# Opening of an eight-core hybrid decoder layer: x by rows no longer loaded, four key chunks ahead of the queries, queries as full-precision column tiles

## The chip, the cores and the metric

One Trainium2 chip, eight cores, one launch. Every core runs the same program on its own 64 of the 512 tokens, and on two tokens ahead of these (carried for the convolution of the last stage); all cores read the same weights. The metric is the device time of the slowest core in microseconds, the median of the runs shown.

## The reference

One decoder layer on x (512 tokens of 1024), float32:

```
a = rmsnorm(x, g_mix);  proj = a @ w_in
# eight forgetting-attention heads (FoX) and eight block-sparse ALiBi heads (MoBA), 64 wide
log_f = log_sigmoid(f_logit + b_forget);  c = cumsum(log_f)
FoX logit[t, s] = q_t . k_s / 8 + c[t] - c[s], causal, softmax, times v
MoBA logit[t, s] = q_t . k_s / 8 - slope * (t - s), causal (two blocks of 256: both are kept)
h = x + [rmsnorm(o_fox), rmsnorm(o_moba)] @ w_out
h = h + cross_attention(rmsnorm(h), rmsnorm(mem))      # 256 memory tokens, 4 heads
h = h + (silu(conv3(a w_g)) * (a w_u)) @ w_down        # a = rmsnorm(h), d_ff 2816
out = rmsnorm(h, g_final)
```

Every core computes keys and values of all 512 tokens for both head groups, and queries of its own 66 tokens only.

## The kernel before

**Stream.** All weights, x and mem reach the core as one stream of 512 KB chunks (128 partitions x 1024 floats), issued by SP in the order of `RING` into slots (`ring_slots`); a slot is loaded again when what it held has been cut (`split`) or used (`used`). The order begins with xT (x transposed, four chunks of two 128-feature slices) and w0, of which xT0, w0 and xT1 come as halves; then w1, the rows of x ("xs", four chunks, for the sums of squares), w2, w3, and so on. In group 0 (FoX) the weight chunks are three key chunks, four query chunks, the last key chunk and four value chunks; in group 1 (MoBA) four keys, four queries, four values. Small loads (`vec`, own tokens `h` and `xot`, constants `cst`) are issued between them.

**Precision.** TensorE multiplies float32 in two recorded passes per matmul, at full precision. Most products are instead taken as three single-pass matmuls of rounded operands (`mm3`): each operand is rounded by ScalarE into a high part (`round_w`, line 555) and VectorE subtracts that from the original for the low part (`cut_w`, line 561). Chunks in `DIRECT` are not cut and are multiplied in float32.

**Opening, group 0.** Sixteen matmuls on zeros start TensorE. Then, for each of the eight 128-feature slices k of x, as its high and low part come, two matmuls give the forget logits (lines 1666 and 1667, weights `wf` in a high and a low part) and three the first key chunk. Then key chunks 1 and 2 (24 matmuls of 512 columns each), the step `RX`, the queries, key chunk 3, and value tiles. ScalarE squares the rows of x with a row sum (line 775), and VectorE takes 1/sqrt by three Newton steps (`inv_rms`, from line 577) for all 512 tokens and the own ones, and copies them over a tile (`spread`, line 1123). `RX` turns that tile by TensorE (line 1569) and ScalarE copies it as `r_row`, by which VectorE scales the keys (`k_scale`, line 1141). The queries use `xot`, the own 66 tokens transposed and scaled by the gain: group 0 in float32 with all 66 tokens as output rows and 512 columns (`t_chunk`, line 1558); group 1 with two chunks cut and two in float32. VectorE scales them (`QS`), TensorE turns them (`QT`), and high and low parts are taken. The carried two tokens of all heads are scored together (line 1599); it is the first matmul of the scores.

**Order.** `first_steps` writes by hand the order of steps on TensorE (`PE_STEPS`) and on ScalarE and VectorE (`EW_STEPS`). Each engine runs its list in order, so an instruction that waits holds all behind it. A value tile (`V`, 24 matmuls of 256 columns) goes to one of three PSUM banks in turn and needs that the bank's former tile has been scaled. Behind group 0 and 1 come the memory keys and values, W_o, cross attention, the gated MLP (up stage in `own_rows`, line 1825: 64 own tokens twice, as two 64-row output tiles of 256 columns each) and W_down.

**POOL** clears tiles and makes the causal and ALiBi masks, for which it waits for `cst`.

Of the kernel before, what the change touches and what calls it, by code (L numbers as in the profile page):

```python
# [28 lines left out]
P = 128  # L29
# [7 lines left out]
NH = 8  # L37
# [28 lines left out]
KQ_ORDER = [[("K", 0), ("K", 1), ("K", 2)] + [("Q", j) for j in range(KT // 2)] + [("K", 3)],  # L66
# [16 lines left out]
DIRECT = {kq_chunk("Q", 0, j) for j in range(KT // 2)} | {kq_chunk("Q", 1, j) for j in (2, 3)} | \  # L83
# [27 lines left out]
HALVED = (("xT", 0), ("w", 0), ("xT", 1))  # L111


def pieces(e):

    return 2 if e[0] == "xT" or e == ("w", 0) else 1
# [3 lines left out]
SPLITS[0] = SPLITS[1] = SPLITS[2]  # L120
ROUNDS = SPLITS
X_PIECE = [1, 3, 4, 5] + [SPLITS[RPOS[("xT", k // 2)]] - 1 + k % 2 for k in range(4, KT)]
W0_PIECE = [2, 6]
SQUARED = [sum(e[0] in ("xs", "ms") for e in RING[:r + 1]) for r in range(NRING)]
# [9 lines left out]
FIRST_OF = {kind: e for e, (kind, _) in OPENING.items()}  # L134

# [8 lines left out]
def ring_slots():  # L144
# [4 lines left out]
    for r, e in enumerate(RING):  # L149
        for s in range(n, n + OPENING.get(e, ("", 0))[1]):  # L150
            free[s], n = -1, s + 1
        s = min(free, key=lambda s: (free[s], s)) if r >= RPOS[("w", MEMV0)] else r % RAW
# [5 lines left out]
        if SLOT_KIND[s] == "T":  # L158
            del free[s]
# [53 lines left out]
def first_steps():  # L213
# [7 lines left out]
    seen = RPOS[("w", 2)]  # L221
# [37 lines left out]
    def group(g, tail):  # L259
        c0 = W_IN * g  # L260
        S, T, Y = (lambda t: ("S", 5 * g + t)), (lambda t: ("T", 5 * g + t)), (lambda p: ("Y", NPAIR * g + p))
        if g == 0:
            pe.extend([("K", 0, 1), ("K", 0, 2), ("RX",)] + [("Q", 0, j) for j in range(KT // 2)])
            ew.extend([("RX",), ("K", 0, 0), ("K", 0, 1), ("KL", 0, 0), ("KL", 0, 1)])
            cut_chunk(kq_chunk("K", 0, 3))
            ew.append(("K", 0, 2))
            cut_chunk(W_IN - 4)
            ew.append(("KL", 0, 2))
            cut_chunk(W_IN - 3)
            ew.extend([("C0",), ("QS", 0), ("C1",)])  # L270
            unit(("K", 0, 3))
        else:
            for p in range(NPAIR):
# [5 lines left out]
                cut_after(c0 + p)  # L279
# [3 lines left out]
            pe.extend([("Q", g, j) for j in range(KT // 2)])  # L283
# [4 lines left out]
        if g == 0:  # L288
            ew.append(("C2",))
        unit(("QT", g))  # L290
        if g == 0:
            ew.append(("C3",))
# [4 lines left out]
        for n in range(2 * NT - 1):  # L297
# [9 lines left out]
            if (g, n) == (0, 2):  # L307
                ew.append(("XO",))
# [20 lines left out]
def hymba_layer(nc, stream, own, own_t, small, const, g_final, out):  # L329
    with ExitStack() as ctx:  # L330
# [20 lines left out]
        xot = sb("xot", [P, KT, TOK])  # L351
        a1_h, a1_l = sb("a1_h", [P, KT, TOK], F32R), sb("a1_l", [P, KT, TOK], F32R)
# [3 lines left out]
        y_sq, y_acc = xot[:, 1, :], xot[:, 2:4, :]  # L356

        CLOW, CPACK = 32, 48
        ZLOW = 32
# [16 lines left out]
        with ExitStack() as early:  # L376
            wf = early.enter_context(nc.sbuf_tensor("wf", [P, KT, ZLOW + NH], F32R))
# [10 lines left out]
        r_q = sb("r_q", [P, 1])  # L388
        r_x = sb("r_x", [P, 1])
# [23 lines left out]
        with in_turn() as sbt:  # L413
            sel = sbt("sel", [P, 528 + CPACK - 16], F32R)
            r_row = sbt("r_row", [P, SEQ + MEM])
        with in_turn() as sbt:
# [51 lines left out]
        zeroed, sel_ready, wf_hi, wf_lo = sem("zeroed"), sem("sel_ready"), sem("wf_hi"), sem("wf_lo")  # L468
        xo_scaled, xo_hi, xo_lo = sem("xo_scaled"), sem("xo_hi"), sem("xo_lo")
# [41 lines left out]
        def cut_slot(c):  # L511

            n = CUT_SLOT[c]
            return (w_h[:, n, :], w_l[:, n, :]) if n < HL else (w_h2[:, n - HL, :], w_l2[:, n - HL, :])

# [101 lines left out]
        def _(sp):  # L617
            sp.dma_start(vec[:, :], small).then_inc(vec_landed, 16)
            for r in range(NRING):
                if BEFORE[r] is not None:  # L620
                    if RING[BEFORE[r]][0] in ("xs", "ms"):
                        sp.wait_ge(squared, SQUARED[BEFORE[r]])
                    elif CUT[BEFORE[r]]:
                        sp.wait_ge(split, SPLITS[BEFORE[r]])
                    else:
# [19 lines left out]
                if RING[r] in HALVED:  # L645
                    for e, n in ((0, 0), (1, 0), (0, 1), (2, 0), (2, 1), (1, 1)) if r == 0 else ():
# [5 lines left out]
                if RING[r] == ("xs", 2):  # L652
                    sp.dma_start(h[0:TOK, :], own).then_inc(own_landed, 16)
                if RING[r] == ("xs", 3):
                    sp.dma_start(xot[:, :, :], own_t).then_inc(ownt_landed, 16)
                    sp.dma_start(cst[:, :], const).then_inc(const_landed, 16)
# [7 lines left out]
        def _(pool):  # L664

            for t in (wf, c_hl, q_h, q_l, qc):
# [7 lines left out]
            pool.wait_ge(const_landed, 16)  # L674
# [66 lines left out]
        def _(act):  # L741
            act.wait_ge(vec_landed, 16)
            act.wait_ge(zeroed, 1)
            nc.scalar.activation(wf[:, :, 0:NH], vec[:, V_WF:V_WF + KT * NH].rearrange("p (k n) -> p k n", n=NH),
                                 ACT.Copy).then_inc(wf_hi, 1)

            def round_xt(i):
                r = RPOS[("xT", i)]
                for j in range(2):
# [7 lines left out]
                    if k in (0, 3):  # L757
                        round_w0(k // 3)

            def round_w0(n):  # L760
                if n:
                    entry_landed(act, 1)
                else:
                    act.wait_ge(half_landed[1], 16)
                part_ = slice(512 * n, 512 * (n + 1))
                nc.scalar.activation(cut_slot(0)[0][:, part_], entry(1)[:, part_], ACT.Copy).then_inc(rounded, 1)

            def square_rows(name, i):
# [3 lines left out]
                s = S_X if name == "xs" else S_MEM  # L772
# [1233 lines left out]
```

## Time and profile before

| | us |
|---|---|
| median of 2 runs (319.52 and 321.41) | 320.47 |
| profiled execution | 320.11 |
| its span on the slowest core (core 5) | 318.3 |
| spans of the eight cores | 315.1 to 318.3 |
| TensorE busy / VectorE / ScalarE / POOL | 303.8 / 195.1 / 168.6 / 32.4 |
| loaded | 76.33 MB, mean 240 GB/s |

The page is one execution, recorded on the slowest core; views of other cores of the same execution are also used. Times in a core's rows run from its first instruction. A matmul's record lasts longer than the interval to the next one, since matmuls are pipelined: the pace is read from starts, or from the number of weight loads (PEld) in a stretch. The granted clock is 1.00 at 2.4 GHz and 0.50 at 1.2 GHz.

### The profile page before, as it was taken

Reading aid. Unit: us, or ns where it says so; the run is one execution under the profiler, and the core shown is the slowest. Engines: PE = TensorE matmul, PEld = TensorE weight load, DVE = VectorE, ACT = ScalarE, POOL = GpSimd, SP = SyncE. Lnnn points to the kernel's source line nnn. Section 1 sums busy time; section 2 is a strip of 40 time slices with the busy share of each in tenths; the row PEclk is TensorE's granted clock in tenths of the full one; section 3 lists DMA queues with packets and bytes.
Section 4 is the critical chain, followed back from the end, with each engine's and each line's share of the span. In section 5 each row is a group of like instructions: output and inputs, shape, how many; then the busy total and the mean of one; then the engine's idle time right before and its main releaser. Section 6 shows DMA issues by size and latency. Waiting matters only on the chain.

```text
span 318.3 us, 5275 instructions; the slowest of 8 cores (315.1 to 318.3 us)
## 1 busy us (share of the span) xinstructions
PE 303.8 (95%) x1995; PEld 230.0 (72%) x1995; DVE 195.1 (61%) x398; ACT 168.6 (53%) x306; POOL 32.4 (10%) x53
## 2 busy tenths in 40 slices
PE   7599999999999999999999999999989999999991
PEld 6378479898877589999997595898445665666650
DVE  2454577755477747456679768876937776662125
ACT  3567356536463415344547755666659877752012
POOL 3004930010010102402210000000000000000000
PEclk9789999999999999999999999999999999999998
DMA  6999993331633191009995998999999999999951
GB/s 130 317 323 339 315 298 126 132 134 62 203 132 132 46 299 56 0 25 326 326 342 217 271 339 279 274 300 335 278 346 342 343 329 286 333 350 339 341 194 34
DMA packets 21574, 76.33 MB, mean 240 GB/s; under 512 B 2411, under 2 KB 2539, under 8 KB 21549
## 3 DMA queue, kind: packets, MB, share of 16 engines
q1 hardware_dynamic: 21469, 75.73, 72.7%
q0 software_dynamic: 80, 0.26, 0.3%
q8 instruction: 16, 0.26, 0.3%
q14 instruction: 9, 0.07, 0.1%
HBM read 75.72 MB, written 0.26 MB: 239 GB/s over the span
## 4 chain that ended last, share of the span: by engine, by line
PE 83%; DMA 9%; DVE 4%; ACT 2%; SPq 1%; issue 0%; ACTq 0%
PE bank L1525 22%; PE bank L1526 21%; PE bank L1527 21%; DMA more<-stream 6%; PE bank L1825 6%; PE bank L1558 5%; PE bank L1569 3%; DMA raw<-stream 3%; DVE w_l L561 2%; PE bank L1631 2%; PE bank L1894 1%; PE bank L1666 1%; PE bank L1667 1%; PE bank L1600 1%; PE bank L1599 1%; ACT y_f L913 1%
## 5 line engine op out<-in xcount | busy, mean ns | idle before, releaser
L561 DVE TENSOR_TENSOR w_l<-raw,w_h 128x1024 fp32r<-128x1024 f32 x37 | 44.8, 1222 | 12.7 <-ACT w_h L555 12.7
L555 ACT ACTIVATE w_h<-raw 128x1024 fp32r<-128x1024 f32 x37 | 38.3, 1049 | 5.7 <-PE bank L1527 5.4
L1525 PE MATMUL bank<-w_h,a_l 128*66 128x512 f32 x94 | 38.7, 412 | 1.4 <-DVE a_l L1317 1.2
L1526 PE MATMUL bank<-w_l,a_h 128*66 128x512 f32 x94 | 37.0, 393 | 0.0
L1527 PE MATMUL bank<-w_h,a_h 128*66 128x512 f32 x94 | 36.9, 393 | 0.0
L1525 PE MATMUL bank<-w_h,x_l 128*128 128x256 f32 x128 | 36.7, 287 | 0.0
L1527 PE MATMUL bank<-w_h,x_h 128*128 128x256 f32 x128 | 35.9, 281 | 0.0
L1526 PE MATMUL bank<-w_l,x_h 128*128 128x256 f32 x128 | 35.9, 281 | 0.0
L561 DVE TENSOR_TENSOR w_l<-more,w_h 128x1024 fp32r<-128x1024 f32 x24 | 29.0, 1218 | 3.7 <-ACT w_h L555 3.7
L1525 PE MATMUL bank<-x_h,w_l 128*128 128x512 f32 x64 | 26.6, 415 | 0.0
L555 ACT ACTIVATE w_h<-more 128x1024 fp32r<-128x1024 f32 x24 | 24.8, 1050 | 1.9 <-PE bank L1527 1.9
L1526 PE MATMUL bank<-x_l,w_h 128*128 128x512 f32 x64 | 25.8, 403 | 0.0
L1527 PE MATMUL bank<-x_h,w_h 128*128 128x512 f32 x64 | 25.7, 402 | 0.0
L1525 PEld LDWEIGHTS bank<-w_h,x_l 128*128 128x128 f32 x128 | 24.1, 189 | 0.8 <-issue 0.3
L1526 PEld LDWEIGHTS bank<-w_l,x_h 128*128 128x128 f32 x128 | 24.1, 189 | 0.6 <-issue 0.2
L1527 PEld LDWEIGHTS bank<-w_h,x_h 128*128 128x128 f32 x128 | 24.1, 188 | 0.0
L1525 PEld LDWEIGHTS bank<-w_h,a_l 128*66 128x66 f32 x94 | 12.9, 137 | 10.9 <-DVE a_l L1317 2.2
L1527 PEld LDWEIGHTS bank<-w_h,a_h 128*66 128x66 f32 x94 | 12.8, 136 | 9.0
L1526 PEld LDWEIGHTS bank<-w_l,a_h 128*66 128x66 f32 x94 | 12.9, 137 | 7.9 <-issue 0.9
L1525 PE MATMUL bank<-m_h,w_l 128*128 128x256 f32 x64 | 18.4, 288 | 0.0
L1525 PE MATMUL bank<-w_h,m_l 128*128 128x256 f32 x64 | 18.3, 286 | 0.0
L797 ACT ACTIVATE pr<-lg,minima 128x512 f32<-128x512 f32 (+1 forms) x10 | 7.2, 724 | 20.8 <-DVE minima L1167 20.8
(256 smaller groups left out, 654.5 us busy)
## 6 DMA issues: line engine op xcount, KB each, us to landing
raw<-stream SPq DMA_DIRECT2D x57, 512.0 KB, 9.1
more<-stream SPq DMA_DIRECT2D x47, 512.0 KB, 11.9
more_f<-stream SPq DMA_DIRECT2D x12, 512.0 KB, 12.3
more_m<-stream SPq DMA_DIRECT2D x10, 512.0 KB, 15.7
more_t<-stream SPq DMA_DIRECT2D x4, 512.0 KB, 7.3
k_s<-stream SPq DMA_DIRECT2D x4, 512.0 KB, 11.5
raw<-stream SPq DMA_DIRECT2D x6, 256.0 KB, 7.9
lg<-stream SPq DMA_DIRECT2D x3, 512.0 KB, 17.9
```

The source lines that it names most:

```text
L555: nc.scalar.activation(cut_slot(c)[0], entry(r), ACT.Copy).then_inc(rounded, 1)
L561: nc.vector.tensor_tensor(o_l, entry(r), o_h.bitcast(F32), ALU.subtract).then_inc(split, 1)
L797: nc.scalar.activation(pr[0:rows, t % 2, :], lg[0:rows, t % 2, :], ACT.Exp, scale=-1.0, bias=minima[0:rows, t:t + 1], accum_out=sums[0:row ...
L913: ins = nc.scalar.activation(o[:, k, :], b[:, e * TOK:(e + 1) * TOK], ACT.Copy, scale=col(gain + k))
L1525: nc.tensor.matmul(o, sl, mh, start=start, stop=False)
L1526: nc.tensor.matmul(o, sh, ml, start=False, stop=False)
L1527: return nc.tensor.matmul(o, sh, mh, start=False, stop=stop)
L1558: last = nc.tensor.matmul(o, a_f[:, k, :], w[:, j, :], start=k == first, stop=k == end - 1)
L1569: return nc.tensor.transpose(o, src, ident[0:rows, 0:rows])
L1599: nc.tensor.matmul(both, carried_of(qc, j), k_l[:, j, :], start=first, stop=False)
L1631: last = nc.tensor.matmul(YB[hh * HD:(hh + 1) * HD, 0:TOK], v_f[:, k, p * P + hh * HD:p * P + (hh + 1) * HD], pt[:, n % 2, k, hh * TOK:(hh ...
L1825: ins = nc.tensor.matmul(o[a * OWN:(a + 1) * OWN, 0:256], own(k), w[:, j, a * 256:(a + 1) * 256], start=k == first, stop=k == last_k)
```

## The change

x by rows is not loaded any more. ScalarE squares the chunks of xT, VectorE adds the four results and their two halves, and four matmuls with a column of ones, put inside key chunk 2, sum over the features into a PSUM column (`ones_col`). Key chunk 1 joins chunk 0 in the loop over x's slices (`first_keys`), and four more matmuls on zeros stand behind the first slice. The forget logits use float32 weights times the gain and the raw xT, in four 32-row output tiles. Key chunks 2 and 3 come next, then the queries; the turn of the reciprocals stands inside key chunk 3. VectorE cuts key chunk 3 and value chunk 8 ahead of the Newton steps, and value chunk 9 behind them. Queries of both groups are float32, first the own 64 tokens in two 64-row tiles of 256 columns, then the two carried tokens in four 32-row tiles of 128 columns. All four query chunks of group 1 are in `DIRECT`. The first six stream entries go to slots that only later stages use otherwise. The constants come in three loads, of which nine columns are issued ahead of x.

```diff
-KQ_ORDER = [[("K", 0), ("K", 1), ("K", 2)] + [("Q", j) for j in range(KT // 2)] + [("K", 3)],
+KQ_ORDER = [[("K", p) for p in range(NPAIR)] + [("Q", j) for j in range(KT // 2)],
...
-DIRECT = {kq_chunk("Q", 0, j) for j in range(KT // 2)} | {kq_chunk("Q", 1, j) for j in (2, 3)} | \
+DIRECT = {kq_chunk("Q", 0, j) for j in range(KT // 2)} | {kq_chunk("Q", 1, j) for j in range(KT // 2)} | \
...
-    k3 = kq_chunk("K", 0, 3)
-    order = [("xT", 0), ("w", 0)] + [("xT", i) for i in range(1, 4)] + \
-            [("w", 1), ("xs", 0), ("xs", 1), ("w", 2), ("xs", 2), ("xs", 3), ("w", 3), ("w", 4), ("w", k3)]
-    for c in [c for c in range(5, NW) if c != k3]:
+    order = [("xT", 0), ("w", 0), ("xT", 1), ("w", 1), ("xT", 2), ("xT", 3), ("w", 2), ("w", 3)]
+    for c in range(4, NW):
...
+M0, V0 = SLOT_KIND.index("M"), SLOT_KIND.index("V")
+EARLY = [M0, V0, M0 + 1, V0 + 1, M0 + 2, M0 + 3]
...
-            pe.extend([("K", 0, 1), ("K", 0, 2), ("RX",)] + [("Q", 0, j) for j in range(KT // 2)])
-            ew.extend([("RX",), ("K", 0, 0), ("K", 0, 1), ("KL", 0, 0), ("KL", 0, 1)])
...
+            pe.extend([("K", 0, 2), ("K", 0, 3)] + [("Q", 0)])
+            ew.extend([("RX",), ("K", 0, 0), ("K", 0, 1), ("KL", 0, 0), ("KL", 0, 1), ("K", 0, 2), ("C0",), ("K", 0, 3),
+                       ("C1",), ("KL", 0, 2), ("KL", 0, 3), ("QS", 0), ("C2",)])
...
             sp.dma_start(vec[:, :], small).then_inc(vec_landed, 16)
+            sp.dma_start(cst[:, P:137], const[:, P:137]).then_inc(pos_landed, 16)
...
-                    for e, n in ((0, 0), (1, 0), (0, 1), (2, 0), (2, 1), (1, 1)) if r == 0 else ():
+                    for e, n in ((0, 0), (1, 0), (0, 1), (2, 0), (3, 0), (2, 1), (1, 1), (3, 1)) if r == 0 else ():
...
             for i in range(4):
                 round_xt(i)
-            round_w(act, 1)
-            square_rows("xs", 0)
-            square_rows("xs", 1)
+            square_x(0)
+            square_x(1)
             round_w(act, 2)
-            square_rows("xs", 2)
+            square_x(2)
+            square_x(3)
             act.wait_ge(own_landed, 16)
...
-            square_rows("xs", 3)
-            act.wait_ge(z_done, 1)
-            nc.scalar.activation(fz[1], YB[ZLOW:ZLOW + NH, :], ACT.Copy).then_inc(z_low, 1)
-            act.wait_ge(const_landed, 16)
+            round_w(act, 3)
+            round_w(act, W_IN - 4)
+            round_w(act, W_IN - 3)
+            act.wait_ge(const_landed, 32)
...
             for i in range(4):
                 cut_xt(i)
-            cut_w(dve, 1)
+            add_square(1)
             cut_w(dve, 2)
-            dve.wait_ge(squared, NT)
+            add_square(2)
+            add_square(3)
+            dve.wait_ge(x_added, 3)
+            nc.vector.tensor_tensor(pr[:, 0, :], pr[:, 0, :], pr[:, 1, :], ALU.add).then_inc(x_added, 1)
+            cut_w(dve, 3)
+            cut_w(dve, W_IN - 4)
+            dve.wait_ge(x_summed, 1)
+            dve.wait_ge(cleared, 1)
+            nc.vector.tensor_copy(ss[:, S_X, 0:NT], PT[1][:, 0:NT]).then_inc(cleared, 1)
+            dve.wait_ge(cleared, 2)
             dve.wait_ge(own_squared, 1)
             inv_rms(dve, S_X, ss[:, S_X, 0:NT + 1], P, NT + 1, D)
             spread(S_X, NT)
...
+            cut_w(dve, W_IN - 3)
...
+                    if (c, k) == (NPAIR - 2, 3):
+                        pe.wait_ge(ones_made, 1)
+                        pe.wait_ge(x_added, 4)
+                        for i in range(NT):
+                            last = nc.tensor.matmul(PT[1][:, i:i + 1], pr[:, 0, i * P:(i + 1) * P], ones_col,
+                                                    start=True, stop=True)
+                        last.then_inc(x_summed, 1)
+                    if (c, k) == (NPAIR - 1, 2):
+                        pe.wait_ge(const_landed, 32)
+                        turn_r(NT, 1)
...
+            def queries(g):
...
+                for j in range(KT // 2):
+                    chunk_ready(pe, kq_chunk("Q", g, j))
+                    w = entry(RPOS[("w", kq_chunk("Q", g, j))])
+                    for e in range(2):
+                        k = 2 * j + e
+                        for a in range(2):
+                            nc.tensor.matmul(SC[1][a * OWN:(a + 1) * OWN, 0:256], xot[:, k, 0:OWN],
+                                             w[:, 512 * e + 256 * a:512 * e + 256 * (a + 1)], start=k == 0, stop=k == KT - 1)
+                for j in range(KT // 2):
+                    w = entry(RPOS[("w", kq_chunk("Q", g, j))])
+                    for e in range(2):
+                        k = 2 * j + e
+                        for q in range(NPAIR):
+                            last = nc.tensor.matmul(SC[1][32 * q:32 * q + CARRY, 256:384], xot[:, k, OWN:TOK],
+                                                    w[:, 512 * e + P * q:512 * e + P * (q + 1)], start=k == 0, stop=k == KT - 1)
+                    last.then_inc(used, 1)
...
+            def forget_logits(n):
+                pe.wait_ge(wf_gained, 1)
+                for q in range(4):
+                    k = 4 * n + q
+                    last = nc.tensor.matmul(YB[32 * q:32 * q + NH, :], wf[:, k, :],
+                                            entry(RPOS[("xT", k // 2)])[:, (k % 2) * SEQ:(k % 2 + 1) * SEQ],
+                                            start=n == 0, stop=n == 1)
+                last.then_inc(z_done, 1)
...
+            first_keys(0, 0)
+            for _ in range(4):
+                nc.tensor.matmul(PJ[2][:, :], c_hl[:, 0:P], c_hl[:, :], start=True, stop=True)
+            for k in range(1, 3):
+                first_keys(0, k)
+            for k in range(3):
+                first_keys(1, k)
+            for k in range(3, KT):
+                first_keys(0, k)
+                if k % 4 == 3:
+                    forget_logits(k // 4)
+                first_keys(1, k)
```

## Rows read from the trace of the kernel before

**Rows 1.** The page: TensorE's busy time; POOL's busy tenths in 40 slices.
```profile
PE 303.8 (95%) x1995; PEld 230.0 (72%) x1995; DVE 195.1 (61%) x398; ACT 168.6 (53%) x306; POOL 32.4 (10%) x53
...
POOL 3004930010010102402210000000000000000000
```

**Rows 2.** Waits of TensorE, core 5: us in total, times, longest.
```profile
PE bank L1666 <- DVE x_l L1099: 3.5, 2, 2.3
```

**Rows 3.** Spans and mean granted clock, two of the eight cores.
```profile
core 0: 316.9 us, clock 0.996
...
core 5: 318.3 us, clock 0.985
```

**Rows 4.** Timeline of TensorE, core 0: start, us, operation [idle before <-releaser].
```profile
31.96 0.63 PE L1569 MATMUL bank<-cst,k_s 128*128 128x128 f32 x4 [0.74 <-DVE k_s L1123]
...
54.49 0.41 PE L1599 MATMUL bank<-k_l,qc 128*48 128x512 f32 x1 [0.40 <-issue]
```

**Rows 5.** Timeline of TensorE, core 5, the same two places.
```profile
33.78 0.60 PE L1569 MATMUL bank<-cst,k_s 128*128 128x128 f32 x4
...
55.52 0.40 PE L1599 MATMUL bank<-k_l,qc 128*48 128x512 f32 x1
```

**Rows 6.** Windows, core 5: stretch, length, busy and instructions, PEclk, DMA share, GB/s.
```profile
120.00:139.00 19.00, 19.00 (x164) 18.23 (x163) 9.41 (x23) 8.00 (x16) 5.63 (x9) 1.00 0.03 10
```

**Rows 7.** Timeline of VectorE, core 0: first Newton step, a slow one, spread.
```profile
28.20 0.17 DVE L577 TENSOR_SCALAR ms<-ss 128x5 f32<-128x5 f32 x1 [3.55 <-ACT raw L775]
...
29.09 0.47 DVE L604 SCALAR_TENSOR_TENSOR rs<-rm,rs 128x5 f32<-128x5 f32 x1
...
31.39 0.43 DVE L1123 COPY k_s<-rs 128x512 f32<-128x512 f32 x1
```

**Rows 8.** Loads of line 651, core 0: issued 15.2 (xs3), 18.1 (w4), to landing.
```profile
L651 SPq DMA_DIRECT2D raw<-stream x1: 387/387/387, 15.2 to 15.2; - x1
DMA to landing us min/median/max: 11.8/11.8/11.8
...
L651 SPq DMA_DIRECT2D raw<-stream x1: 328/328/328, 18.1 to 18.1; - x1
DMA to landing us min/median/max: 13.2/13.2/13.2
```

**Rows 9.** The same, core 5: issues at 17.8 (w3) and 18.5 (w4).
```profile
L651 SPq DMA_DIRECT2D raw<-stream x2: 514/565/616, 17.8 to 18.5; - x2
DMA to landing us min/median/max: 11.5/12.0/12.5
```

**Rows 10.** Windows, core 5: queries 0, keys 1-2, value tile, up, queries 1.
```profile
34.21:41.09 6.88, 6.88 (x19) 2.27 (x18) 4.47 (x6) 3.89 (x6) 6.76 (x5) 1.00 0.88 280
22.58:33.77 11.19, 11.19 (x49) 8.96 (x48) 5.23 (x16) 5.78 (x10) 5.32 (x4) 1.00 1.01 340
46.68:49.51 2.83, 2.83 (x25) 2.83 (x24) 0.94 (x2) 2.80 (x4) 0.00 (x0) 1.00 0.97 345
240.20:243.80 3.60, 3.60 (x33) 2.21 (x32) 2.95 (x3) 3.60 (x5) 0.00 (x0) 1.00 1.00 346
103.35:109.54 6.19, 6.19 (x22) 2.77 (x22) 4.31 (x7) 3.54 (x6) 1.46 (x2) 1.00 0.01 3
```

**Rows 11.** Timeline of TensorE, core 5: sixteen short passes in two tiles.
```profile
71.87 0.69 PE L1631 MATMUL bank<-pt,v_f 128*64 128x66 f32 x16
```

**Rows 12.** The page, groups of instructions: the cut of a chunk and its rounding.
```profile
L561 DVE TENSOR_TENSOR w_l<-raw,w_h 128x1024 fp32r<-128x1024 f32 x37 | 44.8, 1222 | 12.7 <-ACT w_h L555 12.7
L555 ACT ACTIVATE w_h<-raw 128x1024 fp32r<-128x1024 f32 x37 | 38.3, 1049 | 5.7 <-PE bank L1527 5.4
```

**Rows 13.** Windows, core 5, around its first waits: columns as in Rows 6.
```profile
8.20:11.70 3.50, 1.21 (x6) 0.72 (x5) 0.75 (x1) 0.84 (x2) 0.00 (x0) 1.00 0.95 287
11.70:18.50 6.80, 5.60 (x14) 3.51 (x14) 5.36 (x8) 5.87 (x9) 0.00 (x0) 0.50 0.99 350
```

**Rows 14.** Window, core 2, around its first wait.
```profile
9.50:15.30 5.80, 3.40 (x15) 2.30 (x15) 3.32 (x5) 3.97 (x7) 0.00 (x0) 1.00 1.03 338
```

More of the change, by code:

```diff
@@ L110 @@
 CUT = [e[0] in ("xT", "mT") or e[0] == "w" and e[1] not in DIRECT for e in RING]
[L111 removed]
+HALVED = (("xT", 0), ("w", 0), ("xT", 1), ("w", 1))
 def pieces(e):
[L116 removed]
+    return 2 if e[0] == "xT" or e in HALVED else 1
 SPLITS = [sum(cut * pieces(e) for e, cut in zip(RING[:r + 1], CUT)) for r in range(NRING)]
[L120 removed]
+SPLITS[0] = SPLITS[1] = SPLITS[2] = SPLITS[3]
 ROUNDS = SPLITS
[L122 to L124 removed]
+X_PIECE = [1, 3, 4, 6] + [SPLITS[RPOS[("xT", k // 2)]] - 1 + k % 2 for k in range(4, KT)]
+W_PIECE = [[2, 7], [5, 8]]
+WITH_X = {0: [(0, 0)], 2: [(1, 0)], 3: [(0, 1), (1, 1)]}
+SQUARED = [sum(e[0] == "ms" for e in RING[:r + 1]) for r in range(NRING)]
 RAW = 8
@@ L151, in ring_slots @@
             free[s], n = -1, s + 1
-        s = min(free, key=lambda s: (free[s], s)) if r >= RPOS[("w", MEMV0)] else r % RAW
+        if r < len(EARLY):
+            s = EARLY[r]
+        elif r < RPOS[("w", MEMV0)]:
+            s = (r - len(EARLY)) % RAW
+        else:
+            s = min(free, key=lambda s: (free[s], s))
         before.append(last.get(s))
@@ L282, in group @@
             ew.append(("MS",))
-            pe.extend([("Q", g, j) for j in range(KT // 2)])
+            pe.append(("Q", g))
             cut_after(c0 + 4)
@@ L415, in hymba_layer @@
             r_row = sbt("r_row", [P, SEQ + MEM])
+            wf = r_row[:, 0:KT * NH].rearrange("p (k n) -> p k n", n=NH)
         with in_turn() as sbt:
@@ L1644, in unit @@
                 elif s[0] == "QT":
-                    pe.wait_ge(const_landed, 16)
+                    pe.wait_ge(const_landed, 32)
                     pe.wait_ge(q_ready, s[1] + 1)
-                    for p in range(NPAIR):
-                        last = turn(o[:, p * TOK:(p + 1) * TOK], q_tok[0:TOK, p * P:(p + 1) * P], TOK)
+                    for p in range(3):
+                        last = turn(o[:, p * P:(p + 1) * P], q_tok[:, p * P:(p + 1) * P], P)
                 elif s[0] == "V":
@@ L1665, in _, with first_keys @@
+            def first_keys(c, k):
+                wh, wl = w_view(c, "F")
+                o, half = PJ[c][:, :], k // (KT // 2)
+                pe.wait_ge(rounded, max(X_PIECE[k], W_PIECE[c][half]))
+                nc.tensor.matmul(o, wh[:, k, :], x_h[:, k, :], start=k == 0, stop=False)
                 pe.wait_ge(split, X_PIECE[k])
-                nc.tensor.matmul(YB[0:ZLOW + NH, :], wf[:, k, :], x_l[:, k, :], start=k == 0, stop=False)
-                last = nc.tensor.matmul(YB[0:ZLOW + NH, :], wf[:, k, :], x_h[:, k, :], start=False, stop=k == KT - 1)
+                nc.tensor.matmul(o, wh[:, k, :], x_l[:, k, :], start=False, stop=False)
+                pe.wait_ge(split, W_PIECE[c][half])
+                last = nc.tensor.matmul(o, wl[:, k, :], x_h[:, k, :], start=False, stop=k == KT - 1)
```

212 lines of the change are left out of this document (115 added, 97 removed).

## The prediction

> **What bounds the kernel now.** I read the page first: TensorE is busy for 303.8 of 318.3 us [rows 1]. That is not yet a bound, so I read what it waits for [rows 2]: the longest wait on the list, 3.5 us in two pieces, is for x at the start. Past that it hardly waits, so a core ends when TensorE has come through the opening, plus a fixed remainder. Two cores show it. The first matmul of the carried scores (line 1599) starts at 54.49 us on core 0 and at 55.52 on core 5 [rows 4, 5]; their spans are 316.9 and 318.3 [rows 3]; the remainders are 262.4 and 262.8. Whatever moves line 1599 moves the end, if the loads follow. They do: from 120 to 139 us the queues move 10 GB/s [rows 6], because every slot is full and waits for TensorE, so the late stream starts earlier or later with it.
>
> The opening has a second chain, which ends last on core 0. There TensorE waits 0.74 us ahead of the turned reciprocals, as that row's bracket says [rows 4]. The Newton steps that make them begin at 28.20 us, released by a square on ScalarE, and the spread copy ends at 31.39 + 0.43 = 31.8 [rows 7]. That square needs the last rows of x, whose load, issued at 15.2, landed 11.8 us later, at 27.0 [rows 8]. So today the Newton steps start when the queue has delivered that load. On core 5 TensorE itself is late (33.78 us) [rows 5], after its start waits and a slow clock.
>
> **The change, part by part.** The sum runs against the profiled execution: 320.11 us, which is 318.3 of span and 1.8 around it, 0.4 under the median of the runs shown.
>
> *Queries.* Before, group 0 takes 6.88 us and group 1 takes 6.19, the first and the last row of [rows 10]. After, each has 32 recorded passes of 256 columns in two tiles of 64 output rows. The up stage runs exactly that shape: 32 passes in 3.60 us, the fourth row of [rows 10], two passes side by side. New are 64 passes of 128 columns for the carried rows, in four tiles. No row shows four tiles. A whole-array pass of 512 columns takes 6.88 / 16 = 0.43 us, so 128 columns take 0.107: one after the other 6.9 us, two abreast 3.4, four abreast 1.7. The nearest row, 16 short passes in two tiles, spans 0.69 us [rows 11], so even short passes pair up. As many run abreast there as output tiles fit; I take four, 1.7, and keep 6.9 as the other end. Queries: 5.3 us, so −1.6 in group 0 and −0.9 in group 1.
>
> The Trainium skill (TensorEngine Tiling (Array Packing), Tiling Modes) lists four tiles of 128×32 and says that a change of tiling mode drains TensorE. By the first the sum stays as it is. By the second it grows: the up stage's 16 pairs at 0.215 are 3.44 of its 3.60 us, so entering the tiles cost 0.16 there, and four new entries (two groups of forget logits, two of carried rows) would make it 0.6 more, an estimate. No run here shows four tiles.
>
> *Forget logits.* Sixteen passes at the key pitch, 11.19 / 48 = 0.233 us by the second row of [rows 10], make 3.7 us; after, 16 passes of 0.43 four abreast make 1.7. That is −2.0 (bounds −2.0 and, one after the other, +3.2).
>
> *Added on TensorE.* Four one-column matmuls sum the squares inside key chunk 2; the nearest row is the four 128x128 transposes, 0.63 us [rows 4]; each such matmul has two passes, so +0.9 (0.6 to 1.3). Turning three query tiles instead of four costs +0.1 a group. Four more warm-up matmuls lie in a wait for x; uncovered they cost 0.9.
>
> *Loads.* The four loads of x rows (2 MB) go. But nothing waits for fewer bytes in the opening, as Q and V chunks move up in the same queue. Ahead of x now goes a small load of constants: one issue, +0.4 us on every landing (0 to 0.8). Chunk 1 is moved in front of x's second half; the matmuls of two keys per x piece are there to fill that wait, and I count nothing.
>
> *Squares.* They now come from the transposed x: four squares on ScalarE as before, and three adds of a chunk's size and one half on VectorE, 3.5 × 1.22 = 4.3 us [rows 12]. They run while VectorE waits for loads. Uncovered, they would come on top of the next step.
>
> *The Newton steps move, and this decides.* VectorE's program puts two chunk cuts ahead of them, key chunk 3 and value chunk 8, and value chunk 8 stands after the four Q chunks in the queue. Counting KB up to its end: 96.5 and 4.5 of small tables, 2048 in halves, nine full chunks, 264 + 264 own tokens and 360 constants, 7645. Before, the load with exactly 7645 KB up to its end is the one issued at 18.1 on core 0, landing 13.2 us later, at 31.3; on core 5 it lands at 18.5 + 12.5 = 31.0 [rows 8, 9]. The gate of the Newton steps was 5992 KB and becomes 7645. Core 0, in us:
> - chunk 8 landed 31.3 + 0.4 = 31.7
> - ScalarE rounds it, 1.05, and VectorE cuts it, 1.22 [rows 12]: 34.0
> - copy of the sums, 0.2 by the short operations of [rows 7]: 34.2
> - Newton steps and spread: 3.6 before, with POOL's mask work beside them (its busy slices 3 to 5, from 24 us) [rows 1]; three of the steps took 0.47 instead of 0.17, one of them in [rows 7]. POOL waited for the constants, which now come first, so 2.7 (bounds 2.7 and 3.6): 36.9
> - turned reciprocals, 0.5: 37.4
> - the last five slices of key chunk 3, 15 × 0.233 = 3.5: 40.9
> - queries 5.3: 46.2
> - three value tiles, each 2.83 by the third row of [rows 10], and the turned queries, 0.3: 55.0, the first carried score.
>
> Before it was 54.49: +0.5. Core 5 likewise, from 31.4: 54.7 against 55.52, −0.8. The ends: 55.0 + 262.4 and 54.7 + 262.8, less 0.8 from group 1's queries (−0.9 + 0.1): 316.6 and 316.7. With 1.8 around it that is 318.5, if the clock holds.
>
> *What is queued behind.* After the spread VectorE still has the cut of chunk 9, four key scalings, their low parts and the forget logits, now with two adds more (0.7 each, by the half-chunk price of [rows 12]); the scan has moved ahead of the first value tile's scaling. I count that at nothing, as the turned queries come 9 us after the spread; if not covered, TensorE waits at the third value tile. ScalarE's r_row copy waits behind five tiny copies. SP no longer waits in its first 14 ring loads. In group 1 one value chunk's load now waits for the queries' end; its first use comes some 13 us later, after several tiles, so nothing. Two cuts fewer there lie beside TensorE.
>
> *The clock.* TensorE reaches its place in key chunk 3 at about 33: what core 0 had done at 31.2, less 2.0, plus nine key matmuls (2.1), the sums (0.9) and up to 1 for later x. It then stands until 36.9, four microseconds. Core 5 was nearly idle between 8.2 and 11.7 (1.21 of 3.50 busy), and the granted clock was then 0.50, the 1.2 GHz level, for 6.8 us [rows 13]; core 2 stood 2.4 of 5.8 us and kept 1.00 [rows 14]. A slow stretch of 6.8 us costs at most 3.4. Bounds 0 and 3.4; a wait of four is longer than either, so I take 2.2. **Sum:** 320.7 in the profiled execution, 321.0 for the median, +0.2%.
>
> **Rivals.**
> - *The gate doesn't decide* (chunk 8 lands before the squares are summed, so TensorE stays the bound). For it: on core 5 TensorE came after the Newton steps. Against it: the byte count. Then core 5 keeps −2.0 − 1.6 + 0.9 + 0.4 = −2.3 at line 1599 and −0.8 later: 320.1 − 3.1 = 317.0. If the second key also filled the 3.5 us of start waits, 313.5.
> - *Column tiles one after the other* (slower). Place: the carried rows, twice. Price: 6.9 instead of 1.7 each, +10.4, so 331.4. It decides, past 326.9, from 0.073 us a pass (0.027 four abreast, 0.107 alone): 128 passes × 0.046 = 5.9 over the forecast. For it: four tiles are nowhere in the trace. Against it: [rows 11]. Two abreast gives +3.4: 324.4.
> - *The change doesn't free the opening:* the removed 2 MB are replaced at once by Q and V chunks. That is my forecast.
>
> **How the numbers follow.** About 2% (6.4 us) is what a measurement of this kernel can tell from no change, so the limits are 314.1 and 326.9. Forecast 321.0, its own range 318.5 (clock holds) to 323.5 (clock at its worst, Newton 3.6): chance 0.67. Gate not deciding: 0.20, of which 0.05 below 314. Two abreast 0.06; one after the other 0.05; an unseen longer chain 0.02. So faster 0.05, within 0.88, slower 0.07. The range 317.0 to 324.5 leaves out about half of the second case and the slow tails, 0.18.
>
> **What would show it.** VectorE's first Newton step (line 577) some 5 us later than 28.20, directly after a cut released by the landing of a chunk; TensorE idle for about 4 us inside key chunk 3, ahead of the transposes of the spread; a granted clock of 0.5 after it on some cores; the 16 + 64 + 32 passes of the new lines at 0.11 us for a round of four; line 1599 near 55 us. I am wrong if the Newton steps start by 30, if TensorE has no gap there, or if line 1599 comes by 52.

## The result, and the profile after

The changed kernel takes 330.89 us (median of 11 runs) against 319.17 for the kernel before (median of 10 on the same chip): ratio 1.034, 95% interval 1.031 to 1.038, slower by 3.4%. The forecast was 321.0, no change. In some executions, of the kernel before too, one die is granted a lower clock and the time is some per cent longer; the ratios leave these out. The profiled execution took 330.13 us; the longest span is core 1's, 328.3.

The views below are of the changed kernel. The first is the list of spans and granted clocks, two of the eight cores; it answers [rows 3].

```profile
core 0: 323.3 us, clock 0.983
core 1: 328.3 us, clock 0.972
```

TensorE is busy for 306.1 us, against 303.8 in [rows 1], so the 10 us by which the longest span grew are not added work. Next, what TensorE of core 1 waits for (us in total, times, longest), which answers [rows 2]: a wait of 6.7 us that the kernel before did not have. Line 1293 is VectorE's scaling of the queries, line 1659 the matmul that turns them.

```profile
PE bank L1659 <- DVE q_tok L1293: 7.5, 2, 6.7
```

The timeline around it on core 1 (start, us, operation, count; in brackets idle time before it and its releaser), one engine after the other: TensorE, ScalarE, VectorE. Lines 1647 and 1654 are group 1's queries, own and carried tokens.

```profile
104.58 3.62 PE L1647 MATMUL bank<-raw,xot 128*64 128x256 f32 x32
108.14 1.93 PE L1654 MATMUL bank<-raw,xot 128*2 128x128 f32 x64
119.83 0.87 PE L1659 MATMUL bank<-cst,q_tok 128*128 128x128 f32 x3 [6.71 <-DVE q_tok L1293]
...
114.12 1.06 ACT L576 ACTIVATE w_h<-raw 128x1024 fp32r<-128x1024 f32 x1 [12.47 <-DMA raw<-stream]
...
115.28 1.23 DVE L582 TENSOR_TENSOR w_l<-raw,w_h 128x1024 fp32r<-128x1024 f32 x1 [10.52 <-ACT w_h L576]
116.42 0.68 DVE L1175 TENSOR_TENSOR k_s<-bank,r_row 128x512 f32<-128x512 f32 x1
117.80 0.69 DVE L1164 TENSOR_TENSOR k_l<-k_s,k_h 128x512 fp32r<-128x512 f32 x1 [0.70 <-ACT k_h L890]
...
118.94 0.48 DVE L1292 TENSOR_SCALAR q_tok<-bank,r_q 128x256 f32<-128x256 f32 x1
119.34 0.34 DVE L1293 TENSOR_SCALAR q_tok<-bank,r_qc 128x128 f32<-128x128 f32 x1
```

Read it backwards. TensorE's turn waits for the query scaling, though the queries' matmuls end at 110. VectorE stood for 10.5 us at a cut (line 582), and behind that cut its program has the last key's scaling (line 1175), its low part (line 1164) and only then the queries. The cut waited for ScalarE's rounding (line 576), and that for a load. The chunk is value chunk 23, group 1's last. Its load, from the rows of line 675 (SyncE):

```profile
L675 SPq DMA_DIRECT2D raw<-stream x1: 328/328/328, 108.8 to 108.8; - x1
...
DMA to landing us min/median/max: 5.3/5.3/5.3
```

It is issued at 108.8 us, inside the queries: its slot is the one of group 1's first query chunk. In the kernel before, that query chunk was cut, and its slot became free with the cut: the row of value chunk 23's load there, on core 5, has it issued 18 us earlier.

```profile
L651 SPq DMA_DIRECT2D raw<-stream x1: 328/328/328, 90.6 to 90.6; - x1
...
DMA to landing us min/median/max: 3.8/3.8/3.8
```

Now the query chunk is multiplied directly and stays in its slot until its carried passes are through (line 1654).

The load is late, and the change has also moved its cut forward. In the kernel before, the cut of chunk 23 stood behind the query scaling. Core 5 there, VectorE's query scaling (line 1237) and the cut (line 561), then TensorE's turn, which waits for nothing:

```profile
109.74 0.75 DVE L1237 TENSOR_SCALAR q_tok<-bank,r_q 66x512 f32<-66x512 f32 x1 [0.74 <-PE bank L1558]
110.41 1.21 DVE L561 TENSOR_TENSOR w_l<-raw,w_h 128x1024 fp32r<-128x1024 f32 x1
...
112.36 0.41 PE L1569 MATMUL bank<-cst,q_tok 66*128 66x66 f32 x4
```

The order of cuts is made by rule: at the last key of group 1 a line of `first_steps` (`if p >= 2`) cuts the chunk that is next to use that key's place in the cut buffers. Before, that was value chunk 21. Since two query chunks are not cut any more, each later cut moved up by two places, and the same line now cuts value chunk 23.

All cores stand ahead of the turned queries, for 5.1 to 6.7 us, 5.8 in the mean. And the stand has an echo. Windows of core 1 (stretch, length, busy us and instructions of TensorE, weight loads, VectorE, ScalarE, POOL, then granted clock, DMA share, GB/s):

```profile
108.00:112.00 4.00, 4.00 (x83) 3.58 (x81) 0.00 (x0) 0.00 (x0) 0.00 (x0) 1.00 0.13 37
112.00:116.00 4.00, 1.11 (x10) 0.91 (x8) 0.72 (x1) 1.06 (x1) 0.00 (x0) 0.95 1.00 326
116.00:120.00 4.00, 0.17 (x1) 0.21 (x2) 3.30 (x10) 1.22 (x3) 0.62 (x2) 0.50 0.93 278
120.00:124.00 4.00, 4.00 (x20) 4.00 (x20) 1.27 (x6) 0.89 (x4) 0.00 (x0) 0.50 1.01 330
124.00:128.00 4.00, 4.00 (x21) 3.15 (x21) 0.48 (x1) 0.24 (x1) 0.00 (x0) 0.77 0.52 214
```

While TensorE stands, its granted clock falls to 0.50, the 1.2 GHz level, and it works at that until past 124: 20 matmuls in four microseconds where the value tile of [rows 10] has 24 in 2.83.

The opening, on which the forecast was built, came out nearer to it. The same core's timeline, to be laid beside [rows 4, 7]:

```profile
29.48 0.95 PE L1595 MATMUL bank<-y_f,pr 128*128 128x1 f32 x8
36.44 0.63 PE L1659 MATMUL bank<-cst,k_s 128*128 128x128 f32 x4 [1.02 <-DVE k_s L1157]
40.50 3.67 PE L1647 MATMUL bank<-raw,xot 128*64 128x256 f32 x32
44.10 1.93 PE L1654 MATMUL bank<-raw,xot 128*2 128x128 f32 x64
49.85 0.52 PE L1659 MATMUL bank<-cst,q_tok 128*128 128x128 f32 x3 [0.79 <-DVE q_tok L1293]
53.94 0.39 PE L1581 MATMUL bank<-w_h,x_l 128*128 128x256 f32 x1 [0.72 <-DVE v_f L1311]
56.89 0.40 PE L1689 MATMUL bank<-k_l,qc 128*48 128x512 f32 x1
...
32.26 1.22 DVE L582 TENSOR_TENSOR w_l<-more,w_h 128x1024 fp32r<-128x1024 f32 x1 [5.12 <-ACT w_h L576]
33.59 0.17 DVE L598 TENSOR_SCALAR ms<-ss 128x5 f32<-128x5 f32 x1
35.87 0.43 DVE L1157 COPY k_s<-rs 128x512 f32<-128x512 f32 x1
```

The Newton steps (line 598) begin at 33.6, directly behind the cut of value chunk 8. The first carried score (now line 1689) comes at 56.9 on core 1 and at 54.0 on core 0; the mean of the cores is 55.9, against 53.8 before.

### The profile page after: what moved, and what is told of

Same layout as the page of the kernel before. It is cut to its first block, busy times and chain, and to the rows that moved or that the text cites. A ratio compares the mean times of both kernels' runs of the same rounds, so it can differ in the third digit from the quotient of the medians.

```text
span 328.3 us, 5620 instructions; the slowest of 8 cores (323.3 to 328.3 us)
## 1 busy us (share of the span) xinstructions
PE 306.1 (93%) x2161; PEld 235.3 (72%) x2161; DVE 197.9 (60%) x408; ACT 167.6 (51%) x306; POOL 32.9 (10%) x52
## 4 chain that ended last, share of the span: by engine, by line
PE 68%; DMA 13%; DVE 7%; ACT 4%; SPq 4%; issue 3%; DVEq 0%; ACTq 0%
PE bank L1581 18%; PE bank L1582 17%; PE bank L1583 17%; DMA raw<-stream 8%; PE bank L1936 6%; DMA more<-stream 6%; PE bank L1659 3%; DVE w_l L582 2%; SPq L675 2%; PE bank L1624 2%; PE bank L1721 2%; SPq L672 1%; PE bank L1647 1%; PE bank L2005 1%; DVE k_s L1175 1%
## 5 line engine op out<-in xcount | busy, mean ns | idle before, releaser
L582 DVE TENSOR_TENSOR w_l<-raw,w_h 128x1024 fp32r<-128x1024 f32 x31 | 37.3, 1216 | 14.1 <-ACT w_h L576 14.1
L582 DVE TENSOR_TENSOR w_l<-more,w_h 128x1024 fp32r<-128x1024 f32 x27 | 32.7, 1220 | 12.9 <-ACT w_h L576 12.9
L576 ACT ACTIVATE w_h<-raw 128x1024 fp32r<-128x1024 f32 x31 | 32.0, 1049 | 15.5 <-DMA raw<-stream 12.5
L1581 PE MATMUL bank<-w_h,a_l 128*66 128x512 f32 x90 | 37.1, 412 | 1.4 <-DVE a_l L1372 1.2
L576 ACT ACTIVATE w_h<-more 128x1024 fp32r<-128x1024 f32 x27 | 28.1, 1051 | 8.8 <-DMA more<-stream 7.1
L1581 PEld LDWEIGHTS bank<-w_h,a_l 128*66 128x66 f32 x90 | 12.3, 137 | 10.6 <-DVE a_l L1372 2.2
L1581 PE MATMUL bank<-x_h,w_l 128*128 128x512 f32 x48 | 19.4, 404 | 0.0
L1583 PE MATMUL bank<-x_h,w_h 128*128 128x512 f32 x48 | 19.0, 395 | 0.0
L1582 PE MATMUL bank<-x_l,w_h 128*128 128x512 f32 x48 | 18.9, 394 | 0.0
L1583 PE MATMUL bank<-m_h,w_h 128*128 128x256 f32 x64 | 18.0, 281 | 0.0
L1582 PE MATMUL bank<-m_l,w_h 128*128 128x256 f32 x64 | 18.0, 281 | 0.0
```

Source lines behind the costliest of these rows:

```text
L576: nc.scalar.activation(cut_slot(c)[0], entry(r), ACT.Copy).then_inc(rounded, 1)
L582: nc.vector.tensor_tensor(o_l, entry(r), o_h.bitcast(F32), ALU.subtract).then_inc(split, 1)
L1581: nc.tensor.matmul(o, sl, mh, start=start, stop=False)
L1582: nc.tensor.matmul(o, sh, ml, start=False, stop=False)
L1583: return nc.tensor.matmul(o, sh, mh, start=False, stop=stop)
```

## The experiments

Means over the cores are taken from the traces of one execution each; ratios are against the kernel before on the same chip.

**The cut behind the turned queries.** One line of the order. The change has added a cut behind the turned queries, which finds chunk 23 already cut; without the earlier cut it is that line which cuts it. All else is as changed.

```diff
-                if p >= 2:
+                if p == 2:
                     cut_after(c0 + p)
```

> In the changed kernel TensorE stands 5.3 to 6.8 us ahead of the turned queries of group 1, and its clock is at 0.5 for some microseconds behind that. Theory QUEUE: VectorE's scaling of these queries stands in its program behind the cut of value chunk 23 (the last of group 1), and that chunk is loaded into the slot of the first query chunk, which is held until the queries are nearly done. Here only this cut moves, to behind the turned queries. QUEUE expects: the gap falls to under 1 us on every core, no stretch at 0.5 near 112 to 124 us, and 330.9 - 6.0 (mean gap) - 2.4 (clock) = 322 to 323 us. Rival OPENING: the loss is made in the opening, where the first carried score stands at 55.9 us on the mean of the cores against 53.8 before, and the late chunk would be waited for one or two tiles further on: 328 us or more, and a gap of 4 us or more at a value tile.

Measured: 322.81 us, ratio 1.008 (1.006 to 1.011). The same place on core 1:

```profile
107.37 1.93 PE L1654 MATMUL bank<-raw,xot 128*2 128x128 f32 x64
112.18 0.49 PE L1659 MATMUL bank<-cst,q_tok 128*128 128x128 f32 x3
...
109.37 0.48 DVE L1292 TENSOR_SCALAR q_tok<-bank,r_q 128x256 f32<-128x256 f32 x1 [2.73 <-PE bank L1654]
114.72 1.22 DVE L582 TENSOR_TENSOR w_l<-raw,w_h 128x1024 fp32r<-128x1024 f32 x1
```

The queries are scaled as soon as TensorE has them, the turn waits for nothing, the cut of chunk 23 comes at 114.7 without anybody waiting. On all eight cores the gap is gone and the granted clock is 1.00 from 104 to 128 us. The ratio fell by 0.026, 8.4 us. QUEUE holds. OPENING, which expected 328 or more, falls; what is left over the kernel before is 2.9 us, 322.81 against 319.92.

**Carried passes first.** The order of cuts as changed, but a query chunk is released after its own passes, with the carried ones in front.

```diff
                 for j in range(KT // 2):
...
-                        for a in range(2):
+                        for q in range(NPAIR):
...
                 for j in range(KT // 2):
...
-                        for q in range(NPAIR):
+                        for a in range(2):
...
                     last.then_inc(used, 1)
```

> The changed kernel with its order of cuts, but in the queries the 64 passes of the carried tokens stand ahead of the 32 of the own tokens, and each query chunk is released as its own passes end. The first chunk's slot is then released after 1.93 + 3.6/4 = 2.8 us instead of 3.6 + 1.93/4 = 4.1. QUEUE expects the load of value chunk 23, and with it VectorE's scaling of the queries, 1.3 us earlier: gap ahead of the turned queries of group 1 shorter by 1.3, time 329.6 (328.9 to 330.3). OPENING, or any theory in which the queries' own work or another transfer holds the scaling: gap and time unchanged, 330.9.

Measured: 329.65 us, ratio 1.029 (1.026 to 1.033). Mean gap over the cores 4.5 us instead of 5.8. Core 1:

```profile
105.38 1.93 PE L1647 MATMUL bank<-raw,xot 128*2 128x128 f32 x64
107.24 3.67 PE L1654 MATMUL bank<-raw,xot 128*64 128x256 f32 x32
119.09 0.87 PE L1659 MATMUL bank<-cst,q_tok 128*128 128x128 f32 x3 [5.14 <-DVE q_tok L1293]
```

In the mean the gap follows the release of the slot by the 1.3 us that it was moved. It scatters: seven cores have it shorter, by 0.6 to 2.5 us, and core 5 has it longer by 0.4. The intervals of the two ratios overlap, so the time alone would not carry it.

**Work in the gap.**

```diff
+                    for _ in range(22 if s[1] == 1 else 0):
+                        nc.tensor.matmul(o[:, :], x_h[:, 0, 0:P], x_h[:, 0, :], start=True, stop=True)
                     pe.wait_ge(q_ready, s[1] + 1)
```

> The changed kernel with 22 additional matmuls of 512 columns (22 x 0.233 = 5.1 us) in the gap ahead of the turned queries of group 1; their results are overwritten by the transposes. Theory CLOCK (part of QUEUE): the half-speed stretch behind the gap comes from TensorE standing still, so with work in the gap the granted clock stays at 1.00 from 108 to 130 us, and the time falls by 2.2 to 2.6, to about 328.5; the turned queries come when they came before. Rival: the clock falls for another reason, or the extra matmuls come in the way: 330.9 or more.

Measured: 327.9 us (three executions), ratio 1.026 (1.021 to 1.030). Core 1, the windows that were at half speed:

```profile
116.00:120.00 4.00, 4.00 (x31) 3.60 (x31) 2.32 (x9) 1.15 (x5) 0.58 (x2) 1.00 0.98 307
120.00:124.00 4.00, 4.00 (x28) 3.17 (x27) 1.64 (x3) 0.59 (x1) 0.00 (x0) 1.00 0.98 325
```

The granted clock stays at 1.00 from 104 to 128 us on all eight cores. Matmuls whose results are dropped lower the ratio by 0.009, 2.8 us; the intervals just part (1.031 to 1.038 as changed). The price can be read on TensorE itself: from the turned queries to the turn of the next reciprocals, the step `RM`, the same instructions take 9.4 to 10.6 us as changed, 10.0 in the mean, and 8.0 on every core here. CLOCK holds: 5.8 us are the gap itself, and the slow work behind it is 2.0 by these starts and 2.8 by the ratios.

**Newton steps first.** On top of the first experiment, the forecast's gate of the opening is taken away.

```diff
             cut_w(dve, 3)
-            cut_w(dve, W_IN - 4)
             dve.wait_ge(x_summed, 1)
...
               .then_inc(xo_scaled, 1)
+            cut_w(dve, W_IN - 4)
             cut_w(dve, W_IN - 3)
```

> As a1_cut23_behind, and VectorE's Newton steps also stand ahead of the cut of value chunk 8. Theory GATE (the prediction's): that cut's load gates the opening. It expects Newton to start at 30 to 31 us instead of 31.7 to 33.8, no gap of TensorE inside key chunk 3 (1.0 to 2.5 us now), and the first carried score 1 to 2.5 us earlier: 320 to 321 us against 322.5 of a1. Rival SCALAR CHAIN: ScalarE's copy of the reciprocals (r_row) stands behind the rounding of value chunk 9, three copies of selectors and three of logits, and would come at 39 us all the same; the scaled keys and queries then come no earlier, the gap moves from key chunk 3 to the turned queries, and the first carried score and the time stay as in a1, 322 to 323.

Measured: 322.06 us, ratio 1.007 (1.005 to 1.010), not to be told from the first experiment. The first carried score comes at 56.3 in the mean, as there (56.2). Core 3:

```profile
28.88 0.17 DVE L598 TENSOR_SCALAR ms<-ss 128x5 f32<-128x5 f32 x1
40.57 1.29 DVE L1175 TENSOR_TENSOR k_s<-bank,r_row 128x512 f32<-128x512 f32 x2 [4.26 <-ACT r_row L866]
...
32.45 1.06 ACT L576 ACTIVATE w_h<-more 128x1024 fp32r<-128x1024 f32 x1 [7.92 <-DMA more<-stream]
33.99 1.06 ACT L576 ACTIVATE w_h<-more 128x1024 fp32r<-128x1024 f32 x1 [0.48 <-DMA more<-stream]
34.96 1.96 ACT L843 ACTIVATE sel<-cst 32x528 fp32r<-32x528 f32 x3
39.87 0.60 ACT L866 ACTIVATE r_row<-bank 128x512 f32<-128x512 f32 x1
...
50.43 0.52 PE L1659 MATMUL bank<-cst,q_tok 128*128 128x128 f32 x3 [4.36 <-DVE q_tok L1293]
```

The Newton steps start at 29.8 in the mean instead of 33.4, and the gap in key chunk 3 is gone on every core; but ScalarE, which waits for the same two value chunks, copies the reciprocals on core 3 only at 39.9 (38.4 in the mean, 38.6 in the first experiment), VectorE stands for them, and TensorE stands 4.4 us at the turned queries instead (none to 4.5 on the cores, 2.2 in the mean). SCALAR CHAIN holds; the gate that I forecast is real, and behind it stands a second one.

**ScalarE's and VectorE's order.** On top of the first experiment, ScalarE's three selector copies (line 843 above) go behind the third key, VectorE's query scaling ahead of `C1` (the forget logits' minimum), the scan (`C2`) behind the first value tile's scaling. One of the four places of the edit:

```diff
-                       ("C1",), ("KL", 0, 2), ("KL", 0, 3), ("QS", 0), ("C2",)])
+                       ("QS", 0), ("C1",), ("KL", 0, 2), ("KL", 0, 3)])
```

> As a1_cut23_behind, with three orders of the opening changed: ScalarE's three copies of selectors (1.96 us) stand behind the third key's rounding instead of ahead of its copy of the reciprocals, VectorE scales the queries ahead of the forget logits' minimum, and its scan stands behind the first value tile's scaling. The loads are as in a1. Theory SCALAR CHAIN: from the landing of value chunk 9 (about 33 us) the chain is ScalarE's rounding, its copies, the reciprocals' copy, VectorE's key scaling, its scaling of the queries, the turned queries. It expects the reciprocals' copy 2 us earlier (36.5 to 37 us), no waits of 0.3 to 0.9 us at the turned queries and the third value tile, and the first carried score 1 to 1.5 us earlier than a1's 56.2: 321.0 to 322 us. GATE alone (Newton behind the cut of chunk 8) expects the waits to stay: 322.8.

Measured: 323.78 us, ratio 1.006 (1.004 to 1.008), the same as the first experiment within the intervals; the first carried score at 56.6 in the mean. The waits at the turned queries and value tiles are gone on all cores, but TensorE still stood up to 4.3 us at the gate. Neither gate was worth a measurable time while the other stood: this expectation of 1 to 1.5 us missed. Both reorderings together, with the loads as they were, have not been run.

**Value chunks ahead of the query chunks.** What both gates wait for is the landing of value chunks 8 and 9. On top of the first experiment:

```diff
-    order = [..., ("w", 2), ("w", 3)]
-    for c in range(4, NW):
+    order = [..., ("w", 2), ("w", 3), ("w", W_IN - 4), ("w", W_IN - 3)]
+    for c in [c for c in range(4, NW) if c not in (W_IN - 4, W_IN - 3)]:
```

> As a1_cut23_behind, but value chunks 8 and 9 stand ahead of group 0's four query chunks in the stream, so that they land some 5 to 6 us earlier (about 26 and 27 us); the engines' orders are as in a1. Theory GATE with SCALAR CHAIN: Newton starts when TensorE has summed the squares (29 to 30.5 us), TensorE has no gap inside key chunk 3, and the reciprocals' copy comes right after the turn, at about 35; then scaled queries and the first carried score come 2.5 to 3.5 us earlier than a1's 56.2, and the time is 319.5 to 320.5. Rival TENSOR: TensorE itself is the bound of the opening, so that only the gap in key chunk 3 goes (0.6 to 3.1 us) and query chunks, landing later, are waited for in its place: 322 or more.

Measured: 320.48 us, ratio 0.995 (0.992 to 0.998). Core 1, ScalarE's second value chunk and copy of the reciprocals, TensorE's turn and turned queries:

```profile
26.59 1.06 ACT L576 ACTIVATE w_h<-raw 128x1024 fp32r<-128x1024 f32 x1 [0.46 <-DMA raw<-stream]
34.35 0.60 ACT L866 ACTIVATE r_row<-bank 128x512 f32<-128x512 f32 x1 [1.39 <-PE bank L1659]
...
33.71 0.60 PE L1659 MATMUL bank<-cst,k_s 128*128 128x128 f32 x4
46.15 0.49 PE L1659 MATMUL bank<-cst,q_tok 128*128 128x128 f32 x3
```

Chunk 9 is rounded at 26.6 instead of 32.7 on this core in the first experiment; neither turn has a wait ahead of it, on any core, and the first carried score comes at 53.0 in the mean, 3.2 earlier than in the first experiment.

**Both.** The last two experiments together.

> b1_values_first and the orders of b0_order together. If the opening is one chain from landing to first carried score (GATE with SCALAR CHAIN), TensorE is left without a wait between key chunk 1 and the first carried score, which then comes at 35.0 (turn's place in key chunk 3) + 4.0 + 5.5 + 2.9 + 0.3 + 5.7 = 53.4 or earlier, 3 to 4 us ahead of a1: 318.5 to 319.5 us, the time of the kernel before. If the gains of b0 and b1 are the same gain, it equals b1.

Measured: 320.9 us, ratio 0.997 (0.995 to 1.000), first carried score 52.9: the same gain as the chunks' order alone.

**The small constants behind x.**

```diff
-            sp.dma_start(cst[:, P:137], const[:, P:137]).then_inc(pos_landed, 16)
...
                 if RING[r] == ("xT", 3):
+                    sp.dma_start(cst[:, P:137], const[:, P:137]).then_inc(pos_landed, 16)
```

> b2_values_first_order, but the small load of nine columns of constants is issued behind the fourth chunk of transposed x instead of ahead of the first. The prediction took this load as 0.4 us (0 to 0.8) on every landing. Theory ISSUE: each load issued earlier holds the next by one issue, 0.46 us, so the first matmul on x and the first carried score come 0.4 us earlier, and the time falls by 0.4 against b2. Rival: the first landings are set by the load of the small tables and scatter from core to core by more than that, and nothing moves: as b2, within 0.5 us.

Measured: 319.38 us, ratio 0.994 (0.991 to 0.996). The first matmul on x comes at 7.4 us in the mean instead of 8.5; of that 0.5 arrives at the first carried score (52.5), as TensorE, now earlier, waits for VectorE's sums and reciprocals (0.3 to 1.6 us on seven cores). The ratios of the last two overlap; the shift of the first matmul is what is shown, and the next run repeats it with 7.8.

**The same kernel again.**

> The kernel b3_values_first_order_pos once more, with more rounds, to see how firmly it lies below the kernel before: ratio 0.994 (0.992 to 0.997) if its first measurement holds; within 0.003 of 1 if that was the scatter of the starts.

Measured again: 319.88 us, ratio 0.994 (0.992 to 0.997). It is faster than the kernel before, by 0.6%: both intervals lie below 1.

**Newton steps first, once more.** On top of that kernel, the edit of the fourth experiment.

> b3_values_first_order_pos, and the cut of value chunk 8 behind the Newton steps (the edit of a4). In b3, TensorE still stood 0.8 to 1.4 us ahead of the turned reciprocals on four cores, with VectorE's cut of chunk 8 directly ahead of the Newton steps. In a4 the same edit gained nothing since ScalarE's copies held the rest. GATE with SCALAR CHAIN expects that here, where the loads no longer hold ScalarE, the Newton steps come 1.2 us earlier on those cores, the wait of TensorE goes, and the time falls by 0.5 to 1 us against c0. Rival TENSOR: TensorE's own work and start bound the slowest core already (it stood nowhere between key chunk 1 and the first carried score in b1 and b2), so nothing changes: within 0.3 us of c0.

Measured: 319.08 us, ratio 0.992 (0.989 to 0.995), 0.8 us below c0, with overlapping intervals. TensorE's wait ahead of the turned reciprocals fell from 0.6 to 1.2 us on all cores to 0.2 or none. This version has the lowest ratio of all; that it beats c0 is not settled.

## Why the prediction was wrong

Step by step, core 1 of the profile, the slowest, against the forecast for a core. The forecast itself was for cores 0 and 5, with the first carried score at 55.0 and 54.7; they had it at 54.0 and 55.9.

- **Queries**: 5.3 forecast, 40.50 to 45.96 = 5.5 measured. Sixty-four passes in four tiles took 44.10 to 45.96 = 1.86, 0.116 for a round of four, against 1.7; the rival of tiles one after the other is out. The Trainium skill (TensorEngine Tiling (Array Packing), Tiling Modes) lists four tiles for 128×32, and the trace agrees. The drain at a change of tiling mode, which the Trainium skill states there, is here at most the 0.1 us between key chunk 3's end and the queries, less than the 0.16 that the prediction gave to one entry.
- **Forget logits** 1.96 (two halves of 0.98) against 1.7, **sums of squares** 0.81 against 0.9: small.
- **The Newton steps**: 33.6 against 34.2, right behind the cut of value chunk 8, and 2.7 us long to the end of the spread, as forecast. That chunk's place in the stream was the right thing to count.
- **The stand in key chunk 3**: four microseconds forecast; measured 1.0 on core 1, none on core 3, 1.5 in the mean and 2.9 at most. TensorE came there at 33.3 to 36.9, not at about 33; 0.6 of that is its later start on x (8.3 in the mean against 7.7 before), the rest is not broken down by a run. Half speed followed on three cores (4, 6 and 7); the others kept 1.00, so most of the 2.2 that the sum set for the clock was not spent here.
- **"I count that at nothing"** (what is queued behind the spread): missed. On core 1 TensorE stood 0.79 at the turned queries and 0.72 at the third value tile; it is the only core with the first wait; three others have the second. With 0.6 us more in the value tiles, a turn of the reciprocals that came 0.5 early became a first carried score 1.9 late. ScalarE goes from the rounding of value chunk 9 (33.4) through three copies of selectors, three of logits and the five short ones that I named, and copies the reciprocals only at 39.3.
- **The fixed remainder** ("if the loads follow. They do"): from the first matmul of the up stage to the end the cores take 78.0 us in the mean before, 77.9 as changed, but 79.3 in the first experiment and 79.8 with the value chunks ahead. TensorE waits there for loads of the late stream, on core 1 of the first experiment 2.2 us in all, the longest 1.0. So what is gained ahead of the last stages does not come out whole at the end; what holds these loads, no run here shows.
- **Group 1's late chunk**, "its first use comes some 13 us later, after several tiles, so nothing": this step failed, and it decides. I saw that the slot is held until the queries' end, and looked for the first matmul that uses the chunk. But its first user is the cut, and VectorE's order has that cut ahead of the last key's scaling and the query scaling, for which TensorE waits at once. It stands there because the change moved it: "Two cuts fewer there lie beside TensorE" counted the cuts that go and not the places of those that stay. Price: 5.8 us in the mean for the gap, and 2.0 to 2.8 for the clock. Moving the cut alone takes 8.4 us off.

With that one cut moved, the kernel takes 322.8, inside the forecast's own range of 318.5 to 323.5. That it lands there is in part luck. In that run the first carried score is 2.4 us later in the mean of the cores than before (56.2 against 53.8); the sum has it 0.2 earlier and sets 2.2 for a slow clock, of which, as changed, five cores show nothing. Group 1's queries give back the 0.8 that was forecast, and the last stages add 1.2 that the sum does not have. So the opening's gate was found rightly and its parts were sized about rightly, but the verdict on the whole was wrong. My slower rival (tiles one after the other) had its 331.4, near the 330.9 measured, for another reason than the one that came.

## What to carry to other kernels

When a change makes a buffer's release later, look up what is loaded into it next and find the first instruction on any engine that waits for that load, not the first matmul that uses the data; then read what stands behind that instruction in its engine's program. When a change takes steps out of an order that is made by rule, read where the remaining ones have moved. When two engines wait for the same load, reordering one of them did not help here; moving the load did. A stand of TensorE can be dearer than its length: here the slow clock behind 5.8 us came to 2.0 or more on top.

## What the runs showed of the hardware

- The 512 KB load of value chunk 23, issued into an almost empty queue (37 GB/s on core 1) with more loads right behind it, took 3.7 to 5.3 us to land over the eight cores of the changed kernel; that of value chunk 22, issued alone some 18 us earlier, took 3.1 to 4.1, and 3.2 on core 1. The Trainium skill (DMA: Bandwidth & Descriptors, Anatomy of one DMA) gives, for loads that GpSimd issues, a fit of 2.0 us and the bytes at 436 GB/s, by which 3.2 is an estimate for this size. The lone loads here, issued by SyncE, lie from 0.1 below to 0.9 above it, those with company 0.5 to 2.1 above.
- A single small load issued ahead of x moved the first matmul on x by more than one issue (0.46 us): it starts at 8.2 to 8.8 us, means of the eight traces with that load in front, and at 7.4 to 7.8 in the three without.
- The 22 added matmuls show that the clock answers to what TensorE does, whether or not the result is used: 1.00 throughout with them, 0.50 behind the gap without. A stand does not always bring the slow clock: in key chunk 3 core 4 fell to 0.50 after 1.9 us, and core 5 kept 1.00 after 2.3.
